# A three-phase attention and retention kernel: gate weights in pieces, two products moved at the turns, middle weights asked for two at a time

**Profile.** One profiled execution on the slowest core, in us unless ns is written; L12 is line 12 of the kernel. 1 busy time (PEld: TensorE's weight loads), 2 busy tenths in 40 slices (PEclk: granted clock), 3 DMA queues, 4 the chain that ended last, 5 costly groups with the idle time before them and its releaser, 6 DMA issues.

```text
span 720.4 us, 16393 instructions; the slowest of 8 cores (711.9 to 720.4 us)
## 1 busy us (share of the span) xinstructions
PE 653.8 (91%) x5045; PEld 369.8 (51%) x5110; DVE 333.1 (46%) x945; ACT 368.2 (51%) x726; POOL 222.4 (31%) x585
## 2 busy tenths in 40 slices
PE   3869999779899989979899889996999999999997
PEld 1434555356565645546555546552444545666643
DVE  2585777414445273454645746562222234222244
ACT  3465665567787767767777657651222201332300
POOL 2054445503343242223422343344122201222210
PEclk9999999999999999989999989999899999999999
DMA  8847996692854845446531341027950068500024
GB/s 167 169 148 190 224 246 156 129 155 54 111 53 83 103 51 77 64 70 88 68 44 34 74 76 34 20 40 140 170 109 1 1 207 260 193 1 1 2 103 146
DMA packets 84903, 73.15 MB, mean 102 GB/s; under 512 B 63249, under 2 KB 65425, under 8 KB 84050
## 3 DMA queue, kind: packets, MB, share of 16 engines
q1 hardware_dynamic: 61682, 46.77, 25.3%
q0 software_dynamic: 23136, 25.33, 24.9%
HBM read 68.77 MB, written 17.83 MB: 120 GB/s over the span
## 4 chain that ended last, share of the span: by engine, by line
PE 65%; DMA 11%; issue 7%; DVE 6%; ACT 6%; POOL 3%; SPq 1%; DVEq 0%; POOLq 0%; ACTq 0%
PE psall L785 12%; PE psall L1044 8%; PE psall L1008 7%; PE psall L1032 7%; PE psall L1014 7%; PE psall L813 7%; PE psall L915 6%; DMA WB<-w_in 4%; PE psall L875 4%; ACT TMP L1151 3%; PE psall L944 2%; DMA OAB<-x_p 2%; DMA WA<-w_in 1%; DMA WB<-x_p 1%; PE psall L857 1%
## 5 line engine op out<-in xcount | busy, mean ns | idle before, releaser
L1151 ACT ACTIVATE TMP<-psall,consts 128x768 bf16<-128x768 f32 (+2 forms) x204 | 160.2, 830 | 38.9 <-PE psall L857 17.0
L1538 DVE SCALAR_TENSOR_TENSOR TMP<-TMP,psall 128x512 f32<-128x512 f32 (+2 forms) x80 | 47.4, 594 | 119.2 <-PE psall L1032 65.7
L813 PE MATMUL psall<-WA,XNT 128*128 128x512 bf16 (+1 forms) x419 | 92.0, 380 | 5.9 <-DVE XNT L1283 4.2
L785 PE MATMUL psall<-WB,XNT 128*128 128x512 bf16 (+1 forms) x402 | 88.8, 374 | 6.8 <-DMA WB<-w_in 2.9
L1756 POOL TENSOR_TENSOR KVQ<-TMP 128x512 bf16<-128x512 f32 (+2 forms) x40 | 43.5, 1090 | 150.3 <-DVE TMP L1538 150.3
L1217 ACT ACTIVATE TMP<-psall,consts 128x512 f32<-128x512 f32 (+2 forms) x40 | 24.5, 613 | 125.2 <-PE psall L1008 91.6
L915 PE MATMUL psall<-KVQ,TMP 128*128 128x129 bf16 x1088 | 82.3, 223 | 6.3 <-DVE TMP L1476 4.1
L915 PEld LDWEIGHTS psall<-KVQ,TMP 128*128 128x128 bf16 x1088 | 65.0, 99 | 24.2 <-issue 23.3
L813 PEld LDWEIGHTS psall<-WA,XNT 128*128 128x128 bf16 (+1 forms) x432 | 39.6, 102 | 49.7 <-issue 11.0
L875 PE MATMUL psall<-KVQ 64*128 64x384 bf16 (+2 forms) x408 | 54.6, 316 | 7.3 <-ACT TMP L1151 3.9
L785 PEld LDWEIGHTS psall<-WB,XNT 128*128 128x128 bf16 (+1 forms) x432 | 39.0, 102 | 41.2 <-issue 6.5
(11 more groups left out here) (156 smaller groups left out, 1002.1 us busy)
## 6 DMA issues: line engine op xcount, KB each, us to landing
OAB<-x_p SPq DMA_DIRECT2D x15, 512.0 KB, 8.4
y_p<-KVQ SPq DMA_DIRECT2D x24, 256.0 KB, 2.4
KVQ<-x_p SPq DMA_DIRECT2D x9, 512.0 KB, 5.5
k_p<-TMP SPq DMA_DIRECT2D x16, 256.0 KB, 2.7
v_p<-TMP SPq DMA_DIRECT2D x16, 256.0 KB, 6.0
WB<-w_in POOLq DMA_DIRECT2D x16, 256.0 KB, 7.3
WA<-ck POOLq DMA_DIRECT2D x8, 512.0 KB, 5.4
WA<-cv POOLq DMA_DIRECT2D x8, 512.0 KB, 7.2
```

The lines of the kernel that those rows point to most:

```text
L785: ins = e.matmul(dst, lhsT=XNT[:, kc_, c0:c0 + nt], rhs=Wt[:, kc_, cols], start=(kc_ == 0), stop=(kc_ == 7))
L813: ins = e.matmul(dst, lhsT=XNT[:, c, c0:c0 + nt], rhs=Wt[:, c, cols], start=(c == 0), stop=(c == 7))
L1151: ins = e.activation(out=p[:, 0:768].rearrange("p (c n) -> p c n", c=2)[:, :, c0:nq], in_=two[:, :, c0:nq], func=AF.Exp, bias=btab[:, col: ...
L1538: e.scalar_tensor_tensor(out=u[i][:, 0:n], in0=th[i][:, 0:n], scalar=1.0, in1=banks[4 * half + 2 + m][:, 0:n], op0=ALU.add, op1=ALU.mult). ...
```

**Timings so far.**

| what | us |
|---|---|
| time, median of 3 runs | 723.47 (722.74 to 724.89) |
| the profiled execution, its own time | 721.95 |
| its span, slowest core (core 4) | 720.4 |
| spans of the 8 cores | 711.9 to 720.4 |
| TensorE (PE) busy, slowest core | 653.8 (91%) |
| VectorE (DVE) / ScalarE (ACT) / GpSimd (POOL) busy | 333.1 / 368.2 / 222.4 |
| PE's wait for `WB<-w_in` at line 1008, at the turn from middle to output | 6.2 |
| PE's wait for `WB<-w_in` at line 785, early in the middle | 2.9 |
| `rv` of block 0 at 149.47, 16 matmuls of the same shape as `rz` of block 0 at 154.67 | 1.06 |

**Reference program.**

```python
h = rmsnorm(x, norm_g) @ w_in
qa, ka, va, za, qb, kb, vb, zb, ga, gb = jnp.split(h, _split_points(), axis=-1)
...
ga = jax.nn.sigmoid(ga + b_gate[0])
gb = jax.nn.sigmoid(gb + b_gate[1])
...
oa = (rmsnorm(oa, subln_g) * (1.0 - lam_init)).reshape(B, T, W_A) * jax.nn.silu(za)
ob = rmsnorm(ob).reshape(B, T, W_B) * jax.nn.silu(zb)
m = ga * (oa @ w_oa) + gb * (ob @ w_ob)
return x + m @ w_out
```

**Modification.**

1. `za` of block 14 (the first block of the last attention tile) is computed after the last projection and before the last two turns of q and k (`qtr`, `ktr` of block 16), in bank 7, no longer after them in bank 6. Its tanh waits for the key outputs 15 and 16 and the value output 15.
2. `rz` of a block comes after that block's `ro`, no longer between `rv` and `rs`; so the last product of the middle's filler is `rz` of block 16. `gated_b` waits for its result.
3. `Wgate[1]` is loaded in four pieces from within the middle (after `rq(8,3)`, `rv(15)`, `rk(16)`, `rv(16)`), no longer whole at the turn to the output phase.
4. From block 8 on, the middle's weight pieces are asked for two per block, so that the 20th is asked for at block 14. Before, it was one per block from block 2 and the rest at block 16.

```diff
+        self.nbank["f"] = 1
+        self.add("za", TILES[5][0], self.bank("f"))
         self.add("qtr", 16)
         self.add("ktr", 16)
...
+    EARLY_GATE = (("rq", 8, 3), ("rv", 15), ("rk", 16), ("rv", 16))
...
             if b:
-                base.append(("ro", b - 1))
+                base += [("ro", b - 1), ("rz", b - 1)]
...
-            base += [("rv", b), ("rz", b), ("rs", b), ("ru", b)]
-        base += [("ro", 16)]
+            base += [("rv", b), ("rs", b), ("ru", b)]
+        base += [("ro", 16), ("rz", 16)]
...
+            if f in self.EARLY_GATE:
+                self.add("load_gate1", self.EARLY_GATE.index(f))
...
         def za(b, bk):
+            if b == TILES[5][0]:
+                for last in (15, 16):
+                    e.wait_ge(*at("kob", last))
+                e.wait_ge(*at("v_out", 15))
             gate_tanh("za", "za_mm", b, bk)
...
         def gated_b(b):
             c0, nt = blk_info(b)
             e.wait_ge(*at("brs", b))
+            e.wait_ge(*at("szb", b))
...
-            if b >= FIRST_PIECE:
-                load_piece()
+            for _ in range(2 if 8 <= b < 15 else 1 if FIRST_PIECE <= b < 8 else 0):
+                if pieces:
+                    load_piece()
...
+        def load_gate1(part):
+            if part == 0:
+                e.wait_ge(*at("rq_mm", 8, 3))
+            key = ("w", "gate", 1) if part == 3 else ("w_part", "gate", part)
+            e.dma_start(out=Wgate[1][:, 2 * part:2 * part + 2, :], in_=group(9)[:, 2 * part:2 * part + 2, :]
+                        ).then_inc(up("ld_w_gate_1", *key, by=16), 16)
...
             if state["gate"] == 1:
-                e.wait_ge(*at("ro_mm", 16))
+                e.wait_ge(*at("rz_mm", 16))
...
-                load_gate(1)
```

More of the change, by code:

```diff
@@ L383, in put @@
             step(*f, self.bank("f"))
-            if f[0] == "ro":
+            if f[0] == "rz":
                 later.append(("gated_b", f[1]))
@@ L405, in ready @@
                 return self.made["summed", u]
-            return self.made["root_b" if kind == "gated_b" else "root", u]
+            return max(self.made["root_b", u], self.made["rz", u]) if kind == "gated_b" else self.made["root", u]
         def settle():
@@ L449, in middle @@
             gates.remove((0.0, b))
-            put(("za", b))
+            if b == TILES[5][0]:
+                filled += cost(("za", b))
+            else:
+                put(("za", b))
         groups = [seq[n:n + 2] for n in range(0, len(seq), 2)]
@@ L1759, in pool_program @@
         do = {"proj": proj, "roots": roots, "values": values, "load_keys": load_keys, "rk": rk, "ru": ru, "squares": squares, "sf": sf, "gated_a": gated_a, "ro": ro, "load_gates0": load_gates0,
+              "load_gate1": load_gate1,
               "gate": gate}
```

**Estimate beforehand.** The prediction took TensorE, busy 91% of the span, to set the end, with the change acting where it stands still. Terms -8.8 - 4 + 2.5 - 2 + 1 = -11.3 us gave 712 us, range 706 to 718.

**Effect.** Faster: a run takes 1.0% less time than it did.

The changed kernel takes 717.33 us (median of 4 executions), the kernel before beside it 724.18; the ratio is 0.9896, with a 95% interval of 0.9862 to 0.993.

What follows compares the result with a forecast made beforehand.

Steps and rivals of the forecast that it cites:

- -8.8 (output phase): Turn to the output: the 6.17 us wait for gate weights and the low clock behind it (1.7 + 1.0) all go.
- -4 (wait for retention weights): Early middle: with pieces asked for by block 14, TensorE's 2.92 us wait and the slow product behind it go, about 4 us.
- -2 (waits of the retention's state update `ru`): Middle: `ru` no longer stands right behind `rz`'s silu in the same bank; 2 of its 4.3 us counted as gained.
- +2.5 (first turn): First turn: moved `za` delays the second `za` to about 139.4, losing about 1.3 us; lower clock may add 1.5.
- +1 (projections): Projections: DMA engines already 0.9 busy between 72 and 108 us, so doubled pieces may hold up input loads, +1 us.
- The way to a loss that the forecast named: Starved input loads, blocks 8 to 12 (about 2 us each), plus about 8 us middle bank waits: 728 us; chance slower 0.05.

**Why the prediction was right in its direction and its range, and wrong in two terms.**

The forecast was 712 us (range 706 to 718) out of -8.8 (output phase), -4 (wait for retention weights), -2 (waits of the retention's state update `ru`), +2.5 (first turn) and +1 (projections), together -11.3 us. The measured time is 717.33 us beside 724.18, ratio 0.9896, and the mean span over the cores fell by 6.8 us. That the time still lies in the range, 0.7 us under its upper end, is in part luck: the projections cost 6.7 us more than forecast, and the middle gained 3.0 more.

**The main cause of the outcome.** Two gains and one large loss. The merge-gate weights 1, asked for in pieces during the middle, take away the wait at the turn to the output: 7.5 us less in the output phase (240.2 to 232.7 us), and with that load made whole again the phase goes back to 239.7 us and the kernel to 725.2. The new place of `rz` (the retention's gate product, now behind its output product `ro`) shortens the middle: alone on the kernel before it takes 335.1 to 329.4 us, ratio 0.9921. Against them stand the middle's weight pieces asked for two per block during the projections: alone they make the kernel slower by 0.93% (728.31 us), and with one piece per block and all the rest of the change it took 707.93 and 709.01 us beside 721.52.

**The output phase, expected -8.8, measured -7.5.** The forecast took away the wait for gate weights at the turn and the low clock behind it. Right in mechanism; the size was read off core 4, whose wait of 6.17 us is the longest of the eight (3.5 to 6.2, mean 5.4). On core 4 the phase did shrink by 9.0 us (241.6 to 232.7); the mean of the cores lost less.

**The projections, expected +1, measured +7.7: the term that failed by far.** The forecast saw DMA engines at 0.9 from 72 to 108 us and priced the doubled pieces as input loads that come a little late. The input loads held ScalarE up once on core 4, for 2.6 us. The value stores were what mattered: ScalarE may not overwrite its buffer before the store of two blocks earlier has landed. A store that took 7.8 us at most on core 4 now took 21.56, so ScalarE stood for 11.4 us and TensorE behind it. Then the granted clock of core 4 fell to 0.87 and 0.84 for two stretches of 12 us. With one piece per block the longest such store of that core takes 9.9 us and the projections end at 131.8 us in the mean, as before (131.5), instead of 139.3. With each single piece cut into two requests, same bytes, they end at 131.9: it is the bytes that matter, not the requests. The Trainium skill, page "DMA: Bandwidth & Descriptors", section "Issuing engines are not separate DMA queues", states that DMAs started by ScalarE, SyncE or GpSimd run on the same 16 DMA engines and interleave. By that, a weight load asked for on GpSimd can delay a store asked for on SyncE, and the trace agrees: 21.56 us for a store with two pieces per block, 6.8 at most on the same core with the same number of requests of half the size. The way to a loss that the forecast named, about 10 us in the projections by starved input loads and 8 us of new bank waits in the middle, nearly came true in its first half (7.7 us), by another transfer; the second half did not come.

**The middle, expected -6 (4 for the weights, 2 for `ru`), measured -9.0.** The split was wrong. The weights asked for early gained 1.6 us alone and 1.9 beside the new order, not 4: the wait of 2.92 us for them, read off core 4, is the longest of the eight (0 to 2.9, mean 1.9). The order gained 5.6 alone, not 2. The wait of `ru` for the silu of `rz` (4.3 us on core 4) went entirely, and with it most of a 2.0 us wait behind the retention's scores `rs`; less idle time came with a higher clock. On core 4, 5.7 of 12.2 us are products that run faster (granted clock 0.97 to 0.99), which the forecast left out. Part of it is given back as longer waits for exponentials (3.9 to 7.3 us). The two parts together gain more than the sum of both alone (9.0 against 5.6 + 1.6). With the new order alone, the first `rs` waits for transposed keys, 4.4 us in the mean over the cores, in a stretch with full DMA engines; with the weights asked for earlier this wait is gone. The sizes fit, and no run removed that wait by itself.

**The first turn, expected +2.5, measured +1.9.** The mechanism was right in its core: VectorE reads the turned queries of block 16 only after the silu of the moved `za` (attention's gate product), and the second `za` waits 2.87 us for that bank. It starts 8.9 us after the start of the last projection product on core 4, where 8.8 was forecast. On the three cores whose clock stays up the turn takes 10.5 us, 1.2 more than the 9.3 of the five cores before whose clock stays up; the forecast had 1.3 for this and 1.5 for a low clock. On the other five the clock falls, and the turn takes 12.0 to 12.3 us on four and 13.5 on core 4, where the granted clock is 0.51 from 151 to 158 us. One step missed: the moved `za` doesn't start at once but waits 1.78 us for its own bank, which still holds keys, so it doesn't fill the gap that it was put into. That cost its tanh hardly anything, as the product ends at 148.58 us and key output 16, for which the tanh was forecast to wait, at 148.47. With the product put back the turn is 1.5 us shorter.

**What to carry to other kernels.**

Before a load is moved earlier, look at the stretch that receives it. Here the DMA engines were at 0.85 to 0.97 already (84 to 108 us), and the added bytes told on what had the least slack: not the large input loads but a 256 KB store with two buffers. A product put into a gap fills it only if its bank is free there, and it pushes back whatever stands behind it in the lists of the other engines. Of two requests for weights that were waited for, the one moved into a stretch with the DMA engines at 0.27 to 0.39 (430 to 495 us on core 4) brought 7.5 us, the one moved into a full stretch cost nearly four times what it brought (7.5 us against 1.9). And a wait read off the slowest core is not that of the mean core: both waits for weights were the longest of the eight there.

**What was not expected of the hardware.**

Full DMA engines moved no more for the added demand: with two pieces per block core 4 moved 229 and 203 GB/s at a share of 1.0 from 84 to 108 us, where the kernel before moved 211 and 273 at 0.85 and 0.97. What rose is the spread of landing times (value stores of 256 KB on core 4: 2.5 to 7.8 us with a median of 6.0 before, 2.3 to 21.6 with a median of 5.7 after), and it differs by core: with the doubled pieces alone three cores lost at most 0.6 us and five lost 6.5 to 10.5. The granted clock of core 4 stayed down (0.87, then 0.84) through two stretches of 12 us after TensorE had been held up.
